# Seven block products in place of eight in three second halves of the last MLP of a trunk of layers

### What does this kernel compute?

```python
def rms_norm(x, g, eps=NORM_EPS):
    xf = x.astype(jnp.float32)
    y = xf * lax.rsqrt(jnp.mean(xf * xf, axis=-1, keepdims=True) + eps)
    return (y * g.astype(jnp.float32)).astype(x.dtype)

def sq_relu_mlp(x, w_in, w_out):
    return jnp.square(jax.nn.relu(x @ w_in)) @ w_out
...
    for layer in range(DEPTH):
        hn = rms_norm(h, norm_mix_pre[layer])
        if layer % 2 == 0:
            m = mixer_ab(hn, ab_w_in[e], ab_w_out[e], ...)
        else:
            m = mixer_ret(hn, ret_w_in[o], ret_w_out[o], pos)
        h = h + rms_norm(m, norm_mix_post[layer])
        f = sq_relu_mlp(rms_norm(h, norm_ffn_pre[layer]), ffn_w_in[layer], ffn_w_out[layer])
        h = h + rms_norm(f, norm_ffn_post[layer])
```

### What was edited?

In the first three quarters of the last MLP the second half is a product of two-by-two blocks (tokens and hidden columns in halves, output columns in halves) in seven block products in place of eight. Each block product has its own 1 MB chunk of 24 matmuls; three of the seven chunks are blocks of `w_out`, and four are sums of blocks. GpSimd makes those sums in 12 pieces during the first MLP: it loads 1 MB, does four 128x512 operations, and stores 1 MB to DRAM; the load of `ret_const` now comes behind the pieces in its list. VectorE makes four sums of activation blocks per k (`activation_sums`) in the first halves, which ScalarE and VectorE split into S_high and S_low. The chunks of the second halves are split in two steps (`split_halves_hi`, `split_halves_lo`). VectorE adds each block product to the one or two output blocks that take it (`seven_dve`). hT now lies in place of h. The fourth quarter, and all other parts of the kernel, compute as before.

```diff
-ALL_CHUNKS = FFN1_CHUNK + 8 * QUARTERS
+SEVEN = 3
+FFN1_AT = [FFN1_CHUNK + 11 * q for q in range(SEVEN + 1)]
+ALL_CHUNKS = FFN1_AT[SEVEN] + 8
+HALF = T // 2
+PIECES = CHUNK // T
...
+        S_low, gain_row = ffn("S_low", [4, 4, HALF], F32R), ffn("gain_row", D)
+        hT = [h[:, :, t * P:(t + 1) * P] for t in range(TT)]
+        S_high = nc.alloc_sbuf_tensor_at("S_high", [P, 4, 4, HALF], F32R, offset=start)
+        first_squared = nc.alloc_sbuf_tensor_at("first_squared", [P, 4, T], F32, offset=start + 4 * KT * T)
+        S_both = nc.alloc_sbuf_tensor_at("S_both", [P, 4, HALF], F32, offset=ffn.at - 4 * D)
+        blocks_at = ffn.at - 4 * D - 16 * 2 * T
+        block = [nc.alloc_sbuf_tensor_at(f"block{i}", [P, 4, T], F32, offset=blocks_at + i * 16 * T) for i in range(2)]
...
+        sums_of_blocks = nc.dram_tensor("sums_of_blocks", (SEVEN, 4, P, CHUNK), F32).ap()
+        FACTORS = ((0, False), (1, False), (1, True), (0, True), (3, True), (3, False), (2, True))
+        def chunk_source(c):
+            if c < FFN1_CHUNK:
+                return weights[c][:, :size(c)]
+            q = min((c - FFN1_CHUNK) // 11, SEVEN)
+            i = c - FFN1_AT[q]
+            if q < SEVEN and i >= 4:
+                k, is_sum = FACTORS[i - 4]
+                if is_sum:
+                    return sums_of_blocks[q, k]
+                i = 4 + k
+            return weights[FFN1_CHUNK + 8 * q + i]
...
+        def split_halves_hi(act, c, n):
+            i, m = c % RING, CHUNK // 2
+            act.wait_ge(S(f"raw_loaded{i}"), c // RING * 16 + 16)
+            nc.scalar.activation(WH[i][:, :m], raw[i][:, :m], ACT.Copy).then_inc(S("first_hi"), 1)
+            nc.scalar.activation(WH[i][:, m:], raw[i][:, m:], ACT.Copy).then_inc(S("w_hi"), 1)
+        def split_halves_lo(dve, c, n):
+            i, m = c % RING, CHUNK // 2
+            dve.wait_ge(S("first_hi"), n + 1)
+            nc.vector.tensor_tensor(WL[i][:, :m], raw[i][:, :m], WH[i][:, :m], ALU.subtract)
+            dve.wait_ge(S("w_hi"), c + 1)
+            nc.vector.tensor_tensor(WL[i][:, m:], raw[i][:, m:], WH[i][:, m:], ALU.subtract).then_inc(S("w_lo"), 1)
...
+        def blocks_of(q, t):
+            early, late = slice(t * P, (t + 1) * P), slice(HALF + t * P, HALF + (t + 1) * P)
+            def summed(i):
+                return [(S_high[:, i, k, early], S_low[:, i, k, early]) for k in range(4)]
+            return ([(AH[:, k, early], AL[:, k, early]) for k in range(4)],
+                    [(AH[:, 4 + k, early], AL[:, 4 + k, early]) for k in range(4)],
+                    [(AH[:, 4 + k, late], AL[:, 4 + k, late]) for k in range(4)],
+                    summed(0), summed(1), summed(3), summed(2))
+        SEVEN_BANKS = ((4, 5), (6, 7), (0, 1), (2, 3), (4, 5), (2, 3), (4, 5))
+        ADDED = (False, False, False, False, True, True, True)
+        def seven_pe(pe, use, c, q, done):
+            for i, banks in enumerate(SEVEN_BANKS):
+                ci = c + 4 + i
+                chunk_ready(pe, ci)
+                for t, b in enumerate(banks):
+                    u = use.next(b)
+                    if u > 1:
+                        pe.wait_ge(S(f"acc_free{b}"), u - 1)
+                    for k, (xh, xl) in enumerate(blocks_of(q, t)[i]):
+                        if t == 0 and i < 2:
+                            pe.wait_ge(S("a_lo"), done + 4 * i + k + 1)
+                        if t == 0 and i == 3:
+                            pe.wait_ge(S("sums_lo"), 4 * q + k + 1)
+                        wh, wl = (w[ci % RING][:, k * T:(k + 1) * T] for w in (WH, WL))
+                        mm = pe.matmul(bank[b][:], xh, wh, start=(k == 0 and not ADDED[i]), stop=False, skip_group_check=True)
+                        if t == 0 and k == 0:
+                            mm.then_inc(S("chunk_left"), 1)
+                        pe.matmul(bank[b][:], xh, wl, start=False, stop=False, skip_group_check=True)
+                        mm = pe.matmul(bank[b][:], xl, wh, start=False, stop=(k == 3), skip_group_check=True)
+                    mm.then_inc(S(f"acc_full{b}"), 1)
+        def seven_act(act, use, c, q):
+            for i, banks in enumerate(SEVEN_BANKS):
+                split_halves_hi(act, c + 6 + i, 7 * q + i)
+                for b in banks:
+                    use.next(b)
+                if i == 0:
+                    sums_high(act, q, 3)
+        def sums_high(act, q, k):
+            act.wait_ge(S("s_step"), 16 * q + 4 * k + 4)
+            nc.scalar.activation(S_high[:, :, k, :], S_both[:], ACT.Copy).then_inc(S("sums_hi"), 1)
+        def sums_low(dve, q, k):
+            dve.wait_ge(S("sums_hi"), 4 * q + k + 1)
+            nc.vector.tensor_tensor(S_low[:, :, k, :], S_both[:], S_high[:, :, k, :], ALU.subtract).then_inc(S("sums_lo"), 1)
+        ADDENDS = (((0, 0, 1),), ((0, 0, 1),), ((1, 0, -1),), ((1, 1, 1),), ((0, 1, 1),), ((0, 1, 1),), ((1, 0, 1), (1, 1, 1)))
+        added = {}
+        def seven_dve(dve, use, c, q):
+            for i, banks in enumerate(SEVEN_BANKS):
+                split_halves_lo(dve, c + 6 + i, 7 * q + i)
+                if i == 1:
+                    sums_low(dve, q, 3)
+                for t, b in enumerate(banks):
+                    u = use.next(b)
+                    dve.wait_ge(S(f"acc_full{b}"), u)
+                    for tokens, outputs, sign in ADDENDS[i]:
+                        to = fT[:, 2 * tokens + t, outputs * T:(outputs + 1) * T]
+                        last = added.get((tokens, outputs, t))
+                        added[tokens, outputs, t] = b, u
+                        if last:
+                            dve.wait_ge(S(f"acc_free{last[0]}"), last[1])
+                        if not last:
+                            ins = nc.vector.tensor_scalar(to, bank[b][:], float(sign), None, ALU.mult)
+                        else:
+                            ins = nc.vector.tensor_tensor(to, to, bank[b][:], ALU.add if sign > 0 else ALU.subtract)
+                    ins.then_inc(S(f"acc_free{b}"), 1)
+        def activation_sums(dve, q, k):
+            n = 4 * q + k
+            dve.wait_ge(S("a_square"), 8 * QUARTERS + 8 * q + 4 + k + 1)
+            if n:
+                dve.wait_ge(S("sums_lo"), n)
+            a11, a21 = first_squared[:, k, 0:HALF], first_squared[:, k, HALF:T]
+            a12, a22 = squared[:, k % 2, 0:HALF], squared[:, k % 2, HALF:T]
+            nc.vector.tensor_tensor(S_both[:, 0, :], a21, a22, ALU.add).then_inc(S("s_step"), 1)
+            nc.vector.tensor_tensor(S_both[:, 2, :], a11, a21, ALU.subtract).then_inc(S("s_step"), 1)
+            dve.wait_ge(S("s_step"), 4 * n + 1)
+            nc.vector.tensor_tensor(S_both[:, 1, :], S_both[:, 0, :], a11, ALU.subtract).then_inc(S("s_step"), 1)
+            dve.wait_ge(S("s_step"), 4 * n + 3)
+            nc.vector.tensor_tensor(S_both[:, 3, :], a12, S_both[:, 1, :], ALU.subtract).then_inc(S("s_step"), 1)
+        def weight_sums(pool):
+            pieces = [(q, slice(j * T, (j + 1) * T)) for q in range(SEVEN) for j in range(PIECES)]
+            def load(n):
+                q, cols = pieces[n]
+                if n >= 2:
+                    pool.wait_ge(S("sums_stored"), 16 * (n - 1))
+                at = FFN1_CHUNK + 8 * q + 4
+                pool.dma_start(block[n % 2][:], weights[at:at + 4, :, cols].rearrange("k p c -> p k c")
+                               ).then_inc(S(f"block_loaded{n % 2}"), 16)
+            for n, (q, cols) in enumerate(pieces):
+                pool.wait_ge(S("a_lo"), 2 * n + 4)
+                load(n)
+                pool.wait_ge(S(f"block_loaded{n % 2}"), n // 2 * 16 + 16)
+                b11, b21, b12, b22 = (block[n % 2][:, i, :] for i in range(4))
+                nc.gpsimd.tensor_tensor(b11, b12, b11, ALU.subtract).then_inc(S("sum_step"), 1)
+                pool.wait_ge(S("sum_step"), 4 * n + 1)
+                nc.gpsimd.tensor_tensor(b12, b22, b12, ALU.subtract).then_inc(S("sum_step"), 1)
+                pool.wait_ge(S("sum_step"), 4 * n + 2)
+                nc.gpsimd.tensor_tensor(b22, b22, b11, ALU.subtract).then_inc(S("sum_step"), 1)
+                pool.wait_ge(S("sum_step"), 4 * n + 3)
+                nc.gpsimd.tensor_tensor(b21, b22, b21, ALU.subtract).then_inc(S("sum_step"), 1)
+                pool.wait_ge(S("sum_step"), 4 * n + 4)
+                pool.dma_start(sums_of_blocks[q, :, :, cols].rearrange("k p c -> p k c"), block[n % 2][:]
+                               ).then_inc(S("sums_stored"), 16)
+            pool.wait_ge(S("sums_stored"), 16 * len(pieces))
...
+        def quarter_at(c0, layer, q):
+            return FFN1_AT[q] if layer else c0 + 8 * q
...
-                    out_by_token_pe(pe, use, c, done)
+                    if q < SEVEN:
+                        seven_pe(pe, use, c, q, done)
+                    else:
+                        out_by_token_pe(pe, use, c, done)
...
+                    if layer and q < SEVEN and j > 4:
```

(99 more changed lines are left out.)

### What did one profiled run look like?

How to read it: one execution, slowest core, us unless ns; L and a number is a source line. 1 busy time by engine, 2 the same in 40 slices (tenths; PEclk the granted TensorE clock), 3 DMA queues, 4 the chain that set the end, 5 groups by cost and what they waited for, 6 DMA issues and landing times.

```text
span 1487.4 us, 21897 instructions
## 1 busy us (share of the span) xinstructions
PE 1451.0 (98%) x9722; PEld 1196.1 (80%) x9722; DVE 827.5 (56%) x1038; ACT 509.6 (34%) x590; POOL 68.9 (5%) x65
## 2 busy tenths in 40 slices
PE   9999999998999999998999999999998999999997
PEld 6777787777888888887888888888887888888886
DVE  7758686767645354444746454454437545254455
ACT  7545454533312122223344332423433313122222
POOL 0000000013000000001200000000013000000000
PEclk9989999998999999998999999999998999999999
DMA  5202120102323232231222122122121322323221
GB/s 186 72 18 77 31 77 32 72 30 87 126 87 111 85 109 89 89 109 64 86 77 85 57 96 103 58 91 107 57 85 55 130 85 89 110 85 113 85 98 72
DMA packets 19726, 125.61 MB, mean 84 GB/s; under 512 B 2288, under 2 KB 2288, under 8 KB 5808
## 3 DMA queue, kind: packets, MB, share of 16 engines
q1 hardware_dynamic: 19088, 121.29, 22.9%
q0 software_dynamic: 544, 2.91, 0.6%
HBM read 122.10 MB, written 2.10 MB: 83 GB/s over the span
## 4 chain that ended last, share of the span: by engine, by line
PE 93%; DVE 4%; ACT 1%; issue 1%; POOL 0%; DVEq 0%; POOLq 0%
PE bank L342 21%; PE bank L345 20%; PE bank L348 20%; PE bank L546 4%; PE bank L543 4%; PE bank L547 4%; PE bank L1481 2%; PE bank L1478 2%; PE bank L1475 2%; PE bank L793 2%; PE bank L356 1%; PE bank L800 1%; PE bank L1511 1%; PE bank L1510 1%; PE bank L1509 1%
## 5 line engine op out<-in xcount | busy, mean ns | idle before, releaser
L342 PE MATMUL bank<-XH,WH 128*128 128x512 f32 x944 | 379.1, 402 | 14.7 <-DVE XL L435 12.6
L345 PE MATMUL bank<-XL,WH 128*128 128x512 f32 x944 | 370.6, 393 | 0.0
L348 PE MATMUL bank<-XH,WL 128*128 128x512 f32 x944 | 370.6, 393 | 0.0
L315 DVE TENSOR_TENSOR WL<-raw,WH 128x2048 fp32r<-128x2048 f32 (+1 forms) x111 | 249.7, 2251 | 177.4 <-ACT WH L309 177.4
L309 ACT ACTIVATE WH<-raw 128x2048 fp32r<-128x2048 f32 (+1 forms) x111 | 208.2, 1877 | 277.5 <-DMA raw<-weights 277.5
L342 PEld LDWEIGHTS bank<-XH,WH 128*128 128x128 f32 x944 | 179.5, 190 | 59.5 <-issue 20.3
L345 PEld LDWEIGHTS bank<-XL,WH 128*128 128x128 f32 x944 | 179.7, 190 | 37.9 <-issue 1.9
L348 PEld LDWEIGHTS bank<-XH,WL 128*128 128x128 f32 x944 | 179.1, 190 | 38.4
L659 ACT ACTIVATE AH<-relu 128x512 fp32r<-128x512 f32 x64 | 40.5, 633 | 250.0 <-DVE relu L684 250.0
L684 DVE SCALAR_TENSOR_TENSOR relu<-bank,rB 128x512 f32<-128x512 f32 x64 | 44.2, 690 | 100.0 <-PE bank L348 100.0
L342 PE MATMUL bank<-AH,WH 128*128 128x512 f32 x256 | 99.6, 389 | 0.0
(11 more groups left out here) (329 smaller groups left out, 2037.3 us busy)
## 6 DMA issues: line engine op xcount, KB each, us to landing
raw<-weights SPq DMA_DIRECT2D x107, 1024.0 KB, 4.8
raw<-weights SPq DMA_DIRECT2D x8, 512.0 KB, 4.9
h<-x_fm SPq DMA_DIRECT2D x4, 512.0 KB, 8.1
out_tm<-hT SPq DMA_DIRECT2D x8, 256.0 KB, 2.1
rc<-ret_const POOLq DMA_DIRECT2D x1, 1536.0 KB, 6.9
pp<-pairs POOLq DMA_DIRECT2D x4, 199.0 KB, 4.3
cst<-const SPq DMA_DIRECT2D x1, 641.0 KB, 12.0
gain_row<-last_gain POOLq DMA_DIRECT2D x1, 512.0 KB, 3.5
```

The source lines that it names most:

```text
L315: nc.vector.tensor_tensor(WL[i][:, :n], raw[i][:, :n], WH[i][:, :n], ALU.subtract).then_inc(S("w_lo"), 1)
L342: mm = pe.matmul(bank[b][:], wh, xh, start=(k == 0), stop=False)
L345: mm = pe.matmul(bank[b][:], wh, xl, start=False, stop=False)
L348: mm = pe.matmul(bank[b][:], wl, xh, start=False, stop=(k == len(xs) - 1))
```

### How long did it take before?

| | |
|---|---|
| time, median of 3 runs | 1488.98 us (1488.54 to 1491.99) |
| the profiled execution, its own time | 1489.23 us |
| its span in the profile | 1487.4 us |
| TensorE (PE) busy | 1451.0 us, 98%, 9722 matmuls |
| VectorE (DVE) busy | 827.5 us, 56% |
| ScalarE (ACT) busy | 509.6 us, 34% |
| GpSimd (POOL) busy | 68.9 us, 5% |
| mean granted clock of TensorE | 0.985 of full speed |
| chain of waits, by engine | PE 93%, DVE 4%, ACT 1% |

### What was expected?

TensorE was taken to bound the last MLP through its chain of matmuls, 0.23 us a step. The sum was 1489.0 - 16.6 + 2 + 1 = 1475 us, with a range of 1470 to 1487 us.

### Did it help?

Change in run time: -0.53%.

The changed kernel takes 1481.4 us (median of 6, 1477.62 to 1486.13) where the kernel before took 1488.76 us (median of 6): a ratio of 0.9947, 95% interval 0.9925 to 0.9969, 7.4 us less. The profiled execution took 1482.94 us, with a span of 1481.2 us.

A forecast was written before the change was run, and what follows sets the result against it.

The forecast's parts named there:

- 3 us for all side work: Added to the forecast: 2 us for GpSimd's pieces in the first MLP, 1 us for VectorE stalls in the last.
- 72 steps of 0.23 us, all on the path: Last MLP: 24 of 192 matmuls go from each of three second halves, all on the end-setting path, 16.6 us.
- The ring keeps pace with a product of 5.5 us: Last MLP's second halves: load, copy and half the subtraction take 7.9 us of 11.0 us, so 3 us are left.
- the strongest case for a slower kernel: Late 1 MB loads cost 21 products 1.3 us each, three first-MLP pieces 4 us each: 1511 us; chance of slower 0.11.
- VectorE is near full in the later units: Last MLP's first halves: the first block product covers a delay of some us; stalls of 0 to 3 us expected.
- GpSimd slows VectorE in the first MLP: Three or four pieces fall where TensorE waits for AL, at most 4 us each, likely 1, about 2 us in sum.
- The load of the retention's constants: Load for the retention: it comes later, but still well before its use; no cost was given.

### Why was the prediction right in its direction, and what it mis-sized?

The measured outcome, 7.4 us less, is the difference of two things. Seven block products in place of eight take 72 matmuls off TensorE's chain, and with the change's side work in its way removed (no weight sums, the gain loaded in the fourth quarter, no activation sums in the first quarter) the kernel took 1472.8 us, 15.0 us less than the 1487.8 of the kernel before beside it, and its last MLP 318.27 us in place of 334.20. The changed kernel gives about half of that back: 5.6 us in the last MLP (323.85 against 318.27), 2.1 us in the first, 0.9 us in the final store. The largest single part is the activation sums of the first quarter, 4.7 us. The prediction had the direction and a range that holds the result, 1470 to 1487 us; its middle, 1475 us, was 6.4 us too low, since it allowed 3 us for all side work where 8.5 came.

- **72 steps of 0.23 us, all on the path: 16.6 us.** Right. The last MLP became 15.93 us shorter once nothing else stood in its way. The chunks of successive products are issued every 5.44 us, so a step is 0.227 us and the term 16.3 us; 0.23 is rounded.
- **The ring keeps pace with a product of 5.5 us, 3 us to spare.** Right, and this answers the strongest case for a slower kernel, that late loads would cost every product 1.3 us. Loads landed in 4.8 us (median), the halved split made its second half wait on nothing, and without the side work TensorE waited 0.6 us in the whole last MLP. The slack was a little less than 3 us: from the issue of a load to the end of its split took 8.27 us (1212.06 to 1220.33 us) of the 10.88 us of two products, which leaves 2.6.
- **VectorE is near full in the later units, but the first product covers the delay; stalls of 0 to 3 us, taken as 1.** This is the term that was mis-sized: with the activation sums of the first quarter left out, and nothing else changed, the last MLP took 319.12 us in place of 323.85, 4.7 us less. In the first quarter four units end together, and VectorE stands idle 3.81 us for the chunk behind them; from then on it has no long pause, and the activation sums stand ahead of the split of the second product's chunk in its list. The first product covers 5.4 us of the delay, and TensorE waits 2.2 us behind it. That wait was inside the range. What was missing is that TensorE came back at a granted clock of 0.57 for 4 us, 1.7 us more. Without the sums both were gone. The second and third quarters make the same sums and had no such wait: there the units end one by one, and VectorE still waited up to 4.5 and 3.6 us for a unit to end.
- **Not foreseen: what is released when the sums end.** The gain's load was made to wait for the last activation sum, and so it was issued inside the third quarter's products. A chunk beside it took 7.48 us to land in place of 4.8, 2.7 us more where 2.6 were to spare; VectorE's adds, which stand behind the split of that chunk, freed a bank late, and TensorE waited 1.1 us. With that load moved to the fourth quarter the wait was gone and the last MLP took 1.2 us less (0.6 less than the shortest of three executions with the load in its old place).
- **GpSimd slows VectorE in the first MLP: about 2 us.** The size came out, in part by luck: 2.06 us in the profiled execution, and none (334.27 us against 334.21) without the weight sums. The count was off: in that execution one piece made TensorE wait, the first, for 1.6 us, and not three or four, and three other executions that made the sums lost 1.9, 2.5 and 4.5 us there. What slows down is what has two inputs in the on-chip memory (SBUF): AL's mean went from 692 to 875 ns, while `relu`, which has a bank and one such input, took 690 and 687 ns. The Trainium skill, "SBUF — State Buffer", section "Who interferes with whom", states that a VectorE instruction with two SBUF inputs contends with a GpSimd instruction that reads SBUF, and that one with at most one such input does not, outside VectorE's 2-port modes. The trace agrees with both. The load of the retention's constants, now behind the pieces, was issued at 642.9 us, still 89 us ahead of its first use.
- **Not foreseen: the layout of hT.** With hT in h the final store has pieces of 128 columns and lands in 2.6 us in place of 2.1 (median), at the end where nothing hides it: from the first add behind the last matmul to the end of the span took 13.75 us in place of 12.89, 0.9 us more. With the result stored from rows of 512 columns it took 12.89 us again.

The terms that were shown, -15.93, +5.58, +2.06 and +0.86, add up to -7.4 us; the profiled execution's span fell by 6.2, with 1.2 us more in stages that the change doesn't touch (0.3 ahead of the first MLP, 0.9 in the retention). Over all profiled executions the retention took 444.9 to 446.0 us, 444.9 in one that makes the weight sums and 446.0 in three, so the change need not cost them: the long ones have a slow stretch of the clock at another place (0.97 over 724.0 to 783.2 us in the changed kernel, 1.00 in the same stage before), and why is open. That the terms of one execution meet the 7.4 us between the medians is in part chance, since single executions spread over 8.5 us. Of the 5.6 us, the first quarter's wait and slow clock (3.9) and the gain's load (1.1) account for 5.0; the runs that took one of the two away alone measured 4.7 and 1.2.

### What carries over to other kernels?

When work is taken off the engine that bounds a kernel, cost the new side work at the place where the helpers' lists are fullest, here the first quarter, where four results arrive at once, and not by the average of a stage. Look behind a gap in TensorE's work for a slow stretch and price both (here 2.2 and 1.7 us; two shorter waits, of 1.6 and 1.1 us, had none behind them). And look at what each new semaphore releases: a load that was harmless elsewhere may now start beside the transfers that have the least slack.

### What did the hardware show that was not expected?

- After the idle stretch of 2.2 us in the last MLP TensorE's granted clock was 0.57 over the next 4 us (steps of 0.43 us, the 1.2 GHz level); in the same place it was 0.58 behind a wait of 2.0 us with the weight sums left out, and 0.66 behind one of 1.8 us with the result stored from whole rows. Behind the waits of 1.6 us (first MLP) and 1.1 us (third quarter) of the changed kernel it stayed at 1.00 (the first of the two, and the 4 us behind it):

```profile
395.70:397.30 1.60, 0.06 (x1) 0.00 (x0) 1.56 (x2) 1.60 (x2) 1.30 (x3) 1.00 0.00 0
397.30:401.30 4.00, 3.95 (x17) 3.26 (x18) 2.89 (x2) 0.66 (x1) 0.55 (x1) 1.00 0.92 286
```

  In the execution with the gain loaded later, the first MLP's wait was 2.2 us, steps of 0.43 us followed there too, and that first MLP lost 4.5 us in place of 2.1. The Trainium skill, "TensorE: Matmul & The Clock Gate", section "Wait — 56ns, not 53.3ns?", gives 426.7 ns from start to start for 512 columns at 1.2 GHz and 215.7 ns at 2.4 GHz; the trace agrees with the first (0.43 us) and shows 0.227 us for the second.
- A 512 KB load from GpSimd's queue, 3.7 us from issue to landing, held a 1 MB load of SyncE's queue, issued 1.15 us behind it, up by 2.7 us (7.48 in place of 4.8 us). In three other executions with that load in the same place the chunk took 7.07 to 7.27 us; with it moved away, ScalarE had the chunk 4.9 us after its issue.
- Against each other both engines lose: GpSimd's 128x512 sum took 3.23 us beside VectorE's split and 1.28 to 1.30 us in the next piece.
